# Reordering the start, LayerNorm and cross-attention of a three-branch decoder layer, and moving the last norm's factor to ScalarE

### Which function is being tuned?

```python
h = rmsnorm(x, norm_g)                                  # d_model 1024
q, k, v, g_attn, u_conv, g_conv, q_cross, g_cross, merge = split(h @ w_in)
a = sliding_window_attention(q, k, v, pos, sinks)       # window 128, 8 q heads, 2 kv heads
y_attn = (a * silu(g_attn)) @ w_o_attn
c = silu(layernorm(causal_depthwise_conv31(glu(u_conv))))
y_conv = (c * silu(g_conv)) @ w_pw + b_pw
m = cross_attention(q_cross, rmsnorm(mem) @ w_mem_kv)   # 4 heads of 128, 256 memory tokens
y_cross = (m * silu(g_cross)) @ w_o_cross
g = sigmoid(merge)                                      # three gates per channel
x = x + (g[0] * y_attn + g[1] * y_conv + g[2] * y_cross) @ w_out
out = rmsnorm(x, final_norm_g)
```

### Which lines change?

- Start: K and q of block 0 are projected from x times the norm's gain, and the norm's factor is applied when the result leaves PSUM (`u_k0`, `u_q0`). The K/V weights are requested after the third tile of x instead of the sixth. The second block of x is loaded ahead of the attention's gate weights, and its k, v and first q are projected before the attention loop. The bias tiles are built later, the convolution's weight tiles earlier, on GpSimd.
- LayerNorm: subtraction, scaling and Silu for all four chunks first, then the four products with the gate; the projections between are put ahead of both.
- Cross-attention: the product of 1/sum and the gate runs on GpSimd, the last product of a head is put behind the fills (`x_out`), and the fills are listed by hand (`xfill`) with three merge items in place of six.
- End: the final gain is multiplied in on VectorE before the factor is known, and the factor is applied by ScalarE (one half of the last tile by VectorE); the last tile's halves are sent from the ScalarE and SyncE queues. Output tile 11's projection is moved to behind the merge.

The core of the diff:

```diff
@@ -483,13 +482,13 @@
     tt("pool", E32, ident[:, 0:32], ident[:, 32:64], ALU.add)
     tt("pool", E32, E32, ident[:, 64:96], ALU.add)
     tt("pool", E32, E32, ident[:, 96:128], ALU.add)
-    dma("pool", w_kv, wkv_d, "w_kv", after=[xs[0][:, 5, :]])
+    dma("pool", w_kv, wkv_d, "w_kv", after=[xs[0][:, 2, :]])
     dma("pool", w_q[0], wqg_d[0], "w_q0")
     dma("pool", w_q[1], wqg_d[1], "w_q1")
-    dma("pool", w_ga[0], wqg_d[2], "w_ga0")
-    dma("pool", w_ga[1], wqg_d[3], "w_ga1")
-    for kc in range(KC):
-        dma("sp", xh[:, kc, :], xT_d[kc, :, 0:HALO], "xh%d" % kc, after=[w_kv] if kc == 0 else ())
+    for cg in range(16):
+        tt("pool", Lw[:, cg * 8:(cg + 1) * 8, :], E32.unsqueeze(1).to_broadcast([128, 8, 32]),
+           consts[:, C_WR + cg * 8:C_WR + (cg + 1) * 8].unsqueeze(2).to_broadcast([128, 8, 32]), ALU.mult)
+
     ts("dve", hb2, ccol(C_BGLU + 4, 4), 0.5, ALU.mult)
     act(esink, ccol(C_SINK, 4), AF.Exp)
 
@@ -551,6 +550,16 @@
             mm(bank(b, 128, 256), hTh[:, kc, :], w_kv[:, kc, 128:256], kc == 0, kc == KC - 1)
         copy("dve", kT[:, 0:HALO], bank(b, 0, 128))
         copy("dve", vtok[:, 0, :], bank(b, 128, 256))
+
+    def u_k0(src):
+        b = next_pj()
+        inproj(bank(b), w_kv[:, :, 0:128], 0, src)
+        tt("dve", kT[:, HALO:HALO + TG], bank(b), rstd[0], ALU.mult)
+
+    def u_q0(c, src):
+        b = next_pj()
+        inproj(bank(b), w_q[c // 2], c % 2, src)
+        tt("dve", qT[0][:, c, :], bank(b), rstd[0], ALU.mult)
 
     def u_q(tg, c):
         b = next_pj()
@@ -671,13 +680,14 @@
         act(var, var, AF.Ln, bias=epsT[:, 1:2])
         act(rsl, var, AF.Exp, scale=-0.5)
 
-    def ln_chunk(tg, c):
-        y = ytmp[c % 2]
-        s2 = stmp[c % 2]
-        tt("dve", y, cfp[:, c, :], bank(2), ALU.subtract)
+    def ln_norm(c):
+        y = cfp[:, c, :]
+        tt("dve", y, y, bank(2), ALU.subtract)
         tt("dve", y, y, rsl, ALU.mult)
-        act(s2, y, AF.Silu, bias=ccol(C_LNB + c), scale=ccol(C_LNG + c))
-        tt("dve", gC[tg][:, c, :], s2, sgc[tg % 2][:, c, :], ALU.mult)
+        act(csq[:, c, :], y, AF.Silu, bias=ccol(C_LNB + c), scale=ccol(C_LNG + c))
+
+    def ln_gate(tg, c):
+        tt("dve", gC[tg][:, c, :], csq[:, c, :], sgc[tg % 2][:, c, :], ALU.mult)
 
 
     inv_sqrt_d = 1.0 / math.sqrt(128.0)
@@ -709,7 +719,11 @@
         stt("dve", lx, egx[:, hd, :], 1.0, bank(smb), ALU.add, ALU.mult)
         act(lx, lx, AF.Ln)
         act(lx, lx, AF.Exp, scale=-1.0)
-        tt("dve", tx, lx, xgx[:, hd, :], ALU.mult)
+        tt("pool", tx, lx, xgx[:, hd, :], ALU.mult)
+
+    def x_out(H):
+        tg, hd = H // 4, H % 4
+        ob = 4 if H % 2 == 0 else 2
         tt("dve", gX[tg][:, hd, :], bank(ob), tx, ALU.mult)
 
 
@@ -761,12 +775,13 @@
         z = zbuf[t]
         tt("dve", z, psum[:, zb * 512:(zb + 2) * 512], z, ALU.add)
         act(junk, z, AF.Square, accum_out=ssq[:, t:t + 1])
+        tt("dve", z, z, fg, ALU.mult)
         ts("pool", msq[:, t:t + 1], ssq[:, t:t + 1], 1.0 / D_MODEL, ALU.mult, RMS_EPS, ALU.add)
         tt("pool", rsf[:, t:t + 1], msq[:, t:t + 1], mhalf[:, 0:1], ALU.pow)
 
     def out_b(t):
         z = zbuf[t]
-        stt("dve", z, z, rsf[:, t:t + 1], fg, ALU.mult, ALU.mult)
+        act(z, z, AF.Copy, scale=rsf[:, t:t + 1])
         dma("pool", out_d[t * 128:(t + 1) * 128, :], z, "out%d" % t, final=True)
 
     def out_last(t, zb):
@@ -778,47 +793,58 @@
             zh = z[:, nh * 512:(nh + 1) * 512]
             tt("dve", zh, bank(zb + nh), zh, ALU.add)
             act(junk[:, 0:512], zh, AF.Square, accum_out=ssh[:, nh:nh + 1])
-        tt("pool", ssq[:, t:t + 1], ssh[:, 0:1], ssh[:, 1:2], ALU.add)
-        ts("pool", msq[:, t:t + 1], ssq[:, t:t + 1], 1.0 / D_MODEL, ALU.mult, RMS_EPS, ALU.add)
+            tt("dve", zh, zh, fg[:, nh * 512:(nh + 1) * 512], ALU.mult)
+            if nh == 0:
+                ts("pool", ssh[:, 0:1], ssh[:, 0:1], 1.0 / D_MODEL, ALU.mult, RMS_EPS, ALU.add)
+        ts("pool", msq[:, t:t + 1], ssh[:, 1:2], 1.0 / D_MODEL, ALU.mult, ssh[:, 0:1], ALU.add)
         tt("pool", rsf[:, t:t + 1], msq[:, t:t + 1], mhalf[:, 0:1], ALU.pow)
-        for nh in range(2):
-            zh = z[:, nh * 512:(nh + 1) * 512]
-            stt("dve", zh, zh, rsf[:, t:t + 1], fg[:, nh * 512:(nh + 1) * 512], ALU.mult, ALU.mult)
-            dma(("sp", "pool")[nh], out_d[t * 128:(t + 1) * 128, nh * 512:(nh + 1) * 512], zh, "out%d_%d" % (t, nh), final=True)
-
-
+        act(z[:, 0:512], z[:, 0:512], AF.Copy, scale=rsf[:, t:t + 1])
+        dma("act", out_d[t * 128:(t + 1) * 128, 0:512], z[:, 0:512], "out%d_0" % t, final=True)
+        ts("dve", z[:, 512:1024], z[:, 512:1024], rsf[:, t:t + 1], ALU.mult)
+        dma("sp", out_d[t * 128:(t + 1) * 128, 512:1024], z[:, 512:1024], "out%d_1" % t, final=True)
+
+
+    pj[0] = [0, 1, 2, 3, 4, 5, 6, 7]
+    xg = hT[2]
+    for kc in range(KC):
+        act(hT[0][:, kc, :], xs[0][:, kc, :], AF.Square)
+        ts("dve", xg[:, kc, :], xs[0][:, kc, :], ccol(C_GX + kc), ALU.mult)
+    rms_stats(0)
+    rms_apply(0, range(KC))
+    u_k0(xg)
+    for c in range(4):
+        u_q0(c, xg)
+    xload(1, after=[w_q[1]])
+    for kc in range(KC):
+        dma("sp", xh[:, kc, :], xT_d[kc, :, 0:HALO], "xh%d" % kc)
+    dma("pool", w_ga[0], wqg_d[2], "w_ga0", after=[xs[1][:, 4, :]])
+    dma("pool", w_ga[1], wqg_d[3], "w_ga1")
+    u_v(0)
+    squares("act", hT[1], xs[1])
+    rms_stats(1)
+    rms_apply(1, range(KC))
+    squares("act", hTh, xh)
+    stats(bank(next_pj(), 0, HALO), hTh, rstdh)
+    normed(hTh, xh, C_GX, rstdh)
     copy("dve", posf, posi)
     ts("dve", nhvB[:, 0:1], ccol(C_HV), -BIG, ALU.mult, BIG, ALU.add)
-    build_bias(bias_prev, 128, 257, False)
     build_bias(bias_cur, 128, 258, False)
     build_bias(bias_halo, 0, 256, True)
     for c in range(4):
         ts("dve", esB[:, c * 128:(c + 1) * 128], ones_f, esink[:, c:c + 1], ALU.mult)
-    pj[0] = [0, 1, 2, 3, 4, 5, 6, 7]
-    squares("act", hT[0], xs[0])
-    rms_stats(0)
-    rms_apply(0, range(KC))
-    u_k(0)
-    u_v(0)
-    for c in range(4):
-        u_q(0, c)
-    squares("act", hTh, xh)
-    stats(bank(next_pj(), 0, HALO), hTh, rstdh)
-    normed(hTh, xh, C_GX, rstdh)
+    u_k(1)
+    u_v(1)
+    u_halo()
+    u_q(1, 0)
     for c in range(4):
         u_ga(0, c, next_pj())
-    u_halo()
-    xload(1, after=[w_q[1]])
-    xload(2, after=[w_ga[1]])
+    build_bias(bias_prev, 128, 257, False)
+    xload(2, after=[w_ga[0]])
     for kc in range(KC):
         dma("sp", memT[:, kc, :], memT_d[kc], "memT%d" % kc)
-    squares("pool", hT[1], xs[1])
+    squares("pool", hT[2], xs[0])
+    xload(3)
     pj[0] = [6, 7]
-
-    def lw_part(k):
-        for cg in range(8 * k, 8 * k + 8):
-            tt("pool", Lw[:, cg * 8:(cg + 1) * 8, :], E32.unsqueeze(1).to_broadcast([128, 8, 32]),
-               consts[:, C_WR + cg * 8:C_WR + (cg + 1) * 8].unsqueeze(2).to_broadcast([128, 8, 32]), ALU.mult)
 
     def load_mem():
         dma("pool", wmem_sb[:, :, 0:512], wmem_d[:, :, 0:512], "wmemA")
@@ -835,16 +861,17 @@
 
 
     fill = {
-        1: [lambda: rms_stats(1), lambda: squares("pool", hT[2], xs[0])],
-        2: [lambda: u_k(1), lambda: u_v(1)],
-        3: [lambda: u_q(1, 0), lambda: u_q(1, 1), lambda: u_q(1, 2), lambda: u_q(1, 3), lambda: rms_stats(2)],
-        4: [lambda: u_k(2), lambda: u_q(2, 0)],
-        5: [lambda: u_v(2), lambda: u_q(2, 1)],
+        0: [lambda: u_q(1, 1)],
+        1: [lambda: u_q(1, 2)],
+        2: [lambda: u_q(1, 3), lambda: rms_stats(2)],
+        3: [],
+        4: [lambda: u_q(2, 0), lambda: u_k(2)],
+        5: [lambda: u_q(2, 1), lambda: u_v(2)],
         6: [lambda: u_q(2, 2), lambda: rms_stats(3)],
-        7: [lambda: u_q(2, 3), lambda: mem_norm()],
-        8: [lambda: u_k(3), lambda: u_q(3, 0)],
-        9: [lambda: u_v(3), lambda: u_q(3, 1)],
-        10: [lambda: u_q(3, 2)],
+        7: [lambda: u_q(2, 3)],
+        8: [lambda: u_q(3, 0), lambda: u_k(3)],
+        9: [lambda: u_q(3, 1), lambda: u_v(3)],
+        10: [lambda: u_q(3, 2), lambda: mem_norm()],
         11: [lambda: u_q(3, 3)],
         12: [lambda: mem_k(0), lambda: mem_k(1)],
         13: [lambda: mem_k(2), lambda: mem_k(3)],
@@ -852,12 +879,10 @@
         15: [lambda: mem_v(1)],
     }
     post = {
-        1: [lambda: rms_apply(1, range(8)), lambda: xload(3)],
-        3: [lambda: rms_apply(2, range(0, 8)), lambda: squares("pool", hT[3], xs[1]), load_mem],
-        4: [lambda: squares("pool", memn, memT)],
-        6: [lambda: rms_apply(3, range(0, 4)), lambda: lw_part(0)],
-        7: [lambda: rms_apply(3, range(4, 8)), load_conv],
-        9: [lambda: lw_part(1)],
+        2: [lambda: rms_apply(2, range(0, 4))],
+        3: [lambda: rms_apply(2, range(4, 8)), lambda: squares("pool", hT[3], xs[1]), load_mem],
+        6: [lambda: rms_apply(3, range(0, 4))],
+        7: [lambda: rms_apply(3, range(4, 8)), lambda: squares("pool", memn, memT), load_conv],
         12: [clear_pads],
     }
```

(47 more changed lines are left out.)

### Where does the old version spend its time?

The page is one execution under the profiler, slowest core; times in us unless marked ns, Lnnn a source line. Parts: engine busy times, 40 slices in busy tenths (PEclk is TensorE's granted clock), DMA queues, the critical chain, the costliest instruction groups (busy, mean ns, idle before and its releaser), DMA issues.

```text
span 737.5 us, 11099 instructions; the slowest of 8 cores (734.7 to 737.5 us)
## 1 busy us (share of the span) xinstructions
PE 660.8 (90%) x3536; PEld 288.7 (39%) x3536; DVE 342.7 (46%) x529; ACT 287.0 (39%) x479; POOL 117.2 (16%) x168
## 2 busy tenths in 40 slices
PE   2787996999999999986994989999999999999992
PEld 0333442444434444332341334444444444444440
DVE  5455658435324544545654353334444444444434
ACT  4053564566235464454454562212222222222221
POOL 2083702000000000010000021112222111222212
PEclk9988999899999999997999899999999999999997
DMA  6973873001734233579800019211023001600002
GB/s 150 170 263 115 107 123 58 1 1 26 158 73 99 50 77 74 119 117 164 135 1 0 1 20 128 53 58 57 29 82 118 29 30 56 202 29 30 30 29 114
DMA packets 29224, 58.55 MB, mean 79 GB/s; under 512 B 3760, under 2 KB 18352, under 8 KB 27376
## 3 DMA queue, kind: packets, MB, share of 16 engines
q0 software_dynamic: 9136, 29.62, 22.1%
q1 hardware_dynamic: 20032, 28.22, 13.5%
HBM read 62.09 MB, written 8.39 MB: 96 GB/s over the span
## 4 chain that ended last, share of the span: by engine, by line
PE 72%; ACT 8%; DVE 7%; issue 7%; DMA 4%; SPq 1%; DVEq 0%; POOL 0%; ACTq 0%; POOLq 0%
PE psum L369 65%; PE psum L372 7%; ACT arena L390 7%; DVE arena L393 4%; DMA arena<-xT 3%; DVE arena L410 1%; ACT L390 1%; DVE arena L414 1%; DMA arena<-wkv 1%; SPq L420 1%; DVEq L185 0%; POOL arena L393 0%; ACTq L185 0%; DVEq L165 0%; POOLq L165 0%
## 5 line engine op out<-in xcount | busy, mean ns | idle before, releaser
L369 PE MATMUL psum<-arena 128*128 128x512 bf16 (+3 forms) x2832 | 603.4, 371 | 57.6 <-ACT arena L390 36.9
L369 PEld LDWEIGHTS psum<-arena 128*128 128x128 bf16 x2832 | 265.2, 99 | 393.3 <-issue 113.8
L390 ACT ACTIVATE arena<-psum 128x512 bf16<-128x512 f32 (+1 forms) x244 | 136.0, 595 | 201.2 <-PE psum L369 152.2
L393 DVE TENSOR_TENSOR arena<-psum,arena 128x512 f32<-128x512 f32 (+2 forms) x133 | 99.8, 751 | 150.3 <-PE psum L369 98.1
L390 ACT ACTIVATE arena<-arena 128x512 f32<-128x512 f32 (+6 forms) x140 | 94.3, 678 | 176.7 <-DVE arena L393 141.9
L393 POOL TENSOR_TENSOR arena<-arena 128x512 f32<-128x512 f32 (+5 forms) x100 | 89.0, 906 | 249.0 <-DVE arena L410 209.4
L393 DVE TENSOR_TENSOR arena<-arena 128x512 f32<-128x512 f32 (+2 forms) x102 | 65.2, 639 | 89.8 <-ACT arena L390 83.1
L372 PE MATMUL psum<-arena 128*32 128x512 bf16 (+1 forms) x704 | 63.6, 385 | 4.6 <-ACT arena L390 3.3
L410 DVE SCALAR_TENSOR_TENSOR arena<-arena 128x512 bf16<-128x512 f32 (+4 forms) x65 | 58.0, 945 | 14.3 <-POOL arena L393 7.7
L410 DVE SCALAR_TENSOR_TENSOR arena<-psum,arena 128x512 f32<-128x512 f32 (+2 forms) x52 | 37.0, 712 | 50.2 <-PE psum L369 45.4
L414 DVE CAST arena<-psum 128x512 bf16<-128x512 f32 (+2 forms) x64 | 41.2, 657 | 33.8 <-PE psum L369 33.7
(11 more groups left out here) (13 smaller groups left out, 13.2 us busy)
## 6 DMA issues: line engine op xcount, KB each, us to landing
arena<-win POOLq DMA_DIRECT2D x11, 1024.0 KB, 11.4
arena<-xT SPq DMA_DIRECT2D x32, 256.0 KB, 8.2
arena<-xtok SPq DMA_DIRECT2D x16, 512.0 KB, 4.5
out<-arena POOLq DMA_DIRECT2D x15, 512.0 KB, 3.0
arena<-arena SPq DMA_DIRECT2D x96, 67.5 KB, 2.0
arena<-wo POOLq DMA_DIRECT2D x3, 1024.0 KB, 22.9
arena<-arena SPq DMA_DIRECT2D x32, 67.4 KB, 2.0
arena<-wqg POOLq DMA_DIRECT2D x4, 512.0 KB, 15.7
```

The source lines that it names most:

```text
L369: P.add("pe", lambda e: e.matmul(out, lhsT=lhsT, rhs=rhs, start=start, stop=stop), reads=[lhsT, rhs], writes=[out])
L390: P.add("act", lambda e: e.activation(out=out, in_=in_, func=func, **kw), reads=rd, writes=wr)
L393: P.add(eng, lambda e: e.tensor_tensor(out=out, in0=in0, in1=in1, op=op), reads=[in0, in1], writes=[out])
```

### How long did it take before?

| | before |
|---|---|
| time, median of 2 runs (lowest to highest) | 739.98 us (738.9 to 741.06) |
| profiled execution, its time | 739.02 us |
| profiled execution, its span (slowest core) | 737.5 us |
| TensorE (PE) matmul busy | 660.8 us, 90% |
| VectorE (DVE) busy | 342.7 us, 46% |
| ScalarE (ACT) busy | 287.0 us, 39% |
| GpSimd (POOL) busy | 117.2 us, 16% |
| chain that ended last, share of PE | 72% |
| TensorE idle, put down to ScalarE | 40.2 us (36.9 at L369, 3.3 at L372) |

### Did it help?

The kernel needs nearly the same time, 0.21% less.

The changed kernel takes 738.16 us (median of 31 runs) against 739.29 us for the kernel before: ratio 0.9979, 95% interval 0.9971 to 0.9987. That is 1.6 us of 739.3, and clear of noise, where 17 us were forecast.

The account below looks back on a forecast made before the run. TensorE was taken to bound the kernel, waiting or below full clock where the change acts. Start 5 to 6, door 4, heads 4, end 3, LayerNorm about 1 us: 740 - 17 = 723 us, range 710 to 737.

Parts of the forecast that it names:

- The start: Start of the kernel: earlier K/V weights and block 1's projections in the first attention blocks gain 5 to 6 us.
- The shorter wait for the K/V weights: Start: weights requested two or three x tiles sooner take 2 us off TensorE's 5.63 us wait.
- half of TensorE's idle time and low clock between 40 and 80 us: Start, 40 to 80 us: half of 11.4 us (6.4 idle, about 5 to the clock) is gained.
- the forecast price of the second x block: Start: 2 us of new waiting, as the second x block now comes ahead of the gate weights.
- The door of cross-attention and LayerNorm: Copies ahead of LayerNorm's two passes gain 4 us at cross-attention's door; LayerNorm in the other three blocks about 1 us.
- The heads: Cross-attention's late heads, 1.69 us idle: spreading the fills and three merge items fewer inside give 4 us.
- The prediction's strongest rival: Heads: gate's copy overwrites GpSimd's input, 10 us lost; second x block 5 us idle; 7 regained: 748 us, no own chance.
- The end: Last tiles: scaling passes of 2.48 us go to ScalarE and the gain is multiplied in earlier, 3 us gained.
- GpSimd and ScalarE have slack over the merge stage: Merge stage: work moved to ScalarE and GpSimd has slack and is off the path; no size given.

### Why was the prediction right or wrong?

The change saved 1.6 us of 739.3 (ratio 0.9979, 0.9971 to 0.9987); 17 were forecast. The main cause: its one clear gain, LayerNorm in two passes with the projections ahead of them, was largely taken back by its own start and end, and cross-attention's heads got no shorter, because the gate's copy now waits for a slower GpSimd product. Measured on the chip, each against the changed kernel: LayerNorm put back costs 4.9 us; the bias tiles built first (with the convolution's weight tiles late) save 5.2 us; the old end saves 2.1 us; the gates one head later save 13.9 us.

**The start: 5 to 6 us forecast, 2.0 us lost (3.4 by the cores' median).** The shorter wait for the K/V weights was right: it ends 1.75 us sooner, 2 were forecast. The step that failed was to count half of TensorE's idle time and low clock between 40 and 80 us as recovered, without counting what moved in there. The prediction said nothing of the bias tiles. They left the first 15 us, where VectorE waits for x, for the stretch ahead of the first two blocks' scores, and there GpSimd's squares ran beside them: 44 operations of 8.8 us took 19.2 us, VectorE was busy 35.0 of 40 us, and TensorE waited for them (1.72 us at 60.37, 2.07 at 70.74). Between two kernels that both build the convolution's weight tiles late (ratios 1.0076 and 0.9908 to the kernel before), the place of the bias tiles made 12.4 us; some 4 of them are one VectorE product that met the weight tiles, so the price of the bias tiles alone is not isolated. Nor is the forecast price of the second x block (2 us): in the changed kernel's trace TensorE is idle 6.8 of the 9.4 us from 32.10 to 41.53, behind that block's squares and norm.

**The door of cross-attention and LayerNorm: 4 and about 1 us forecast, 4.9 us measured** by putting LayerNorm and the order of its projections back. Here the prediction was right in the sum. The door is TensorE's long wait ahead of the heads. It is no shorter than before (7.22 us, 6.89 before), but a projection of eight matmuls that stood behind it, 3.57 us at a granted clock of 0.50 (1.2 GHz, right after the wait), now runs ahead of it at a clock of 1.00 (2.4 GHz), in 1.73 us. From the convolution branch's first matmul to the second head's scores the trace is 7.7 us shorter; about 1.8 of them are this lower clock, which the heads' first matmuls now run at (5.63 us at 0.52). The split was off: with LayerNorm put back the door takes 9.30 us, so it gives 2.1 and not 4, and the token blocks ahead of it give some 4 (146.7 us instead of 150.8) and not 1. The prediction had left 3 us of the wait to ScalarE's Silu. More is left: VectorE's passes begin only when the copies now ahead of them are done (326.15 us, where ScalarE had the factor ready at 322.66), and two table loads of 1.28 us stand around the four Silu. What counts is when the last Silu is done, not when the copies are.

**The heads: 4 us forecast by spreading the fills (the projections put between one head's matmuls and the next's), no shorter period found.** A head took 5.20 us before and 5.26 after. The step that failed was to take TensorE's load per head (14 to 22 matmuls) as what the spreading evens out; the heads go round in a ring across three engines. Before, it ran through Ln and Exp (1.36 us), the product and the last product (0.69 each), the gate's copy (0.68) and three exponentials (1.57). The change took the last product out of the ring, 0.69 us, but put in GpSimd's product, 1.15 instead of 0.69, and one more crossing between engines: the sum is the same. The prediction's strongest rival was just this copy, which overwrites the tile that GpSimd's product still reads, but it priced it as a kernel of 748 us. The mechanism was right, the price was not, since the ring became no longer. With the gates one head later the copy no longer waits, the period is 4.24 us and the kernel 723.55; with the product back on VectorE 4.67 us and 728.86. From the second head's scores to the last matmul the change gained 0.2 us in the trace (382.51 to 382.32; 0.9 by the cores' median), with the lower clock moved into it.

**The end: 3 us gained forecast, 2.1 us lost by the run with the old end.** On every core the old end is 1.7 to 2.0 us shorter from the last matmul on than the changed kernel's 17. The prediction counted the passes taken off VectorE (2.48 us) and not what replaced them: a ring through GpSimd's factor and ScalarE, which applies it ahead of the next Square, one tile every 4.36 us against TensorE's 3.5. About 1 us of that is GpSimd's first operation on 128x1, 1.15 us beside VectorE's new gain pass and 0.18 to 0.19 with the old end; no run isolates it. The last send is now that of tile 14, behind the last tile on ScalarE, at 729.31. GpSimd and ScalarE have slack over the merge stage as a whole, as the prediction said; in the last tiles they are the ring.

### What carries over to other kernels?

When work is moved into an idle gap, look at the engine that will do it there and at its neighbour's work at that moment, not only at the engine that was idle: the same 44 small operations cost 8.8 us in one place and 19.2 in another. Where heads or tiles repeat, write down the ring of operations whose sum is the period before moving one of them; an operation moved to an idle engine is still in the ring if a later copy overwrites its input. Here that copy was freed by issuing it one round later. And cut two timelines where the same work is done: a wait that kept its length had here moved behind eight matmuls.

### What did the runs show of the hardware that was not expected?

A VectorE operation whose inputs are both in SBUF can be held for much longer than one GpSimd operation: 7.88 us instead of 0.69, beside sixteen GpSimd operations of 0.60 us each back to back. In all three traces that show it (7.88, 3.59 and 3.29 us) the product ended 0.5 to 1.0 us before GpSimd's run of operations did. In the changed kernel's start three tensor-scalar passes of 128x512, 0.49 us each elsewhere, took 10.06 us beside 9.39 us of GpSimd's. A VectorE operation that reads one of its inputs from PSUM kept its time: with the bias tiles first, one at 70.32 took 0.69 us while GpSimd ran without a break from 70.08 to 79.73. It also goes the other way: GpSimd's tensor-scalar on 128x1 takes 0.18 to 0.19 us with the end as before and 1.15 to 1.22 us beside VectorE's 1.22 us gain pass, and there it is in the path of the last norm.

The Trainium skill, "SBUF — State Buffer", section "Who interferes with whom", says that a VectorE instruction with two SBUF inputs contends with a GpSimd instruction that reads SBUF, and that whichever issues first holds the shared ports for its whole instruction while the other blocks. The 128x1 rows agree with that. The 7.88 us do not fit a wait for one instruction; there the measurement decides.
